# Separate step lists for ScalarE and VectorE ahead of the first expert slot of a hybrid attention and expert block

### Which function is being tuned?

```
h      = rmsnorm(concat(meta, x))
proj   = h @ w_in                       # q, k, v of two attentions, forget logits, two gates
y_a    = differential attention: 2 x 4 maps of width 64, rotary keys and queries, chunk mask
y_b    = forgetting attention: 8 heads, scores + cumulative log-sigmoid of the forget logits
h1     = x + (sigmoid(g_a) * (y_a @ w_bd) + sigmoid(g_b) * (y_b @ w_bf)) @ w_out
h2     = rmsnorm(h1)
q      = h2 @ w_pq;  s = q . subkeys    # 8 heads, two halves of 128 keys
e      = top 16 of the sums of the two top-16 lists      # 128 of 16384 experts for each token
out    = h1 + sum over e of softmax(best) * gelu(h2 . u[e]) * v[e]
```

### Which lines change?

`order` becomes a table with one list for each engine, and `run(engine, work_of)` walks through the engine's own list, then through the common list `rest` (the expert slots), which is as before. PE's list is the old one, cut to PE's steps. ACT and DVE have the same steps as before in other orders (DVE's `headT` has an instruction only for the queries, so its other ten entries are gone). No instruction, wait or buffer is changed; SP and POOL don't use the list.

Where the steps stand now, beside the diff: in the old list ACT and DVE have `xsplit k`, `split (0,k)` by turns; `own`, `norm 1`, `post 1`, `headT 0`, `split (1,0)`, `(1,1)`, `post 2`, `headT 1`, `split (1,2)`, `(1,3)`, `post 3`, `headT 2`, `norm 2`, `post 4`, `headT 3`, `zcopy`, `post 5`, `headT 4`, `forget`, `lam`, `xsplit_rows 0`, `post 6`, `headT 5`, `decay`, `post 7`, `headT 6`, `xsplit_rows 1`, `post 8`, `headT 7`, `xsplit_rows 2`, `post 9`, `headT 8`, `xsplit_rows 3`, `post 10`, `headT 9`, `score 0`, `headT 10`, `score 1`, and so on.

```
--- before.py
+++ after.py
@@ -262,55 +262,53 @@
         gathered = [sem(f"gathered{i}") for i in range(RING)]


-        order = []
-        for k in range(KD):
-            order += [("xsplit", k), ("split", (0, k))]
-
...
-        for m in range(PACKS):
-            order += [("pq", m), ("pqT", m), ("keys", m)]
-            order += [("top", m), ("choose", (m, 0)), ("choose", (m, 1))] * (m < 2) + [("h2dup", 0)] * (m == 1)
-        order += [("soft", 0), ("soft", 1)]
+        order = {
+            "PE": [
+                 ("kv", (0, 0)), ("kv", (0, 3)), ("logits", 0), ("headT", 0), ("kv", (0, 4)), ("headT", 1), ("kv", (1, 4)), ("headT", 2),
...
+                 ("h2dup", 0), ("pq", 2), ("pqT", 2), ("keys", 2), ("pq", 3), ("pqT", 3), ("keys", 3)],
+            "ACT": [
+                 ("split", (0, 0)), ("xsplit", 0), ("xsplit", 1), ("split", (0, 1)), ("xsplit", 2), ("split", (0, 2)), ("xsplit", 3), ("xsplit", 4),
+                 ("split", (0, 3)), ("split", (0, 4)), ("xsplit", 5), ("split", (0, 5)), ("xsplit", 6), ("split", (0, 6)), ("xsplit", 7),
+                 ("split", (0, 7)), ("norm", 0), ("post", 0), ("norm", 1), ("own", 0), ("split", (1, 0)), ("post", 1), ("split", (1, 1)),
+                 ("split", (1, 2)), ("split", (1, 3)), ("norm", 2), ("post", 2), ("headT", 0), ("xsplit_rows", 0), ("post", 3), ("zcopy", 0),
+                 ("headT", 1), ("post", 4), ("headT", 2), ("post", 5), ("lam", 0), ("headT", 3), ("headT", 4), ("post", 6), ("forget", 0),
+                 ("headT", 5), ("xsplit_rows", 1), ("decay", 0), ("post", 7), ("headT", 6), ("xsplit_rows", 2), ("post", 8), ("headT", 7), ("post", 9),
+                 ("headT", 8), ("post", 10), ("headT", 9), ("headT", 10), ("score", 0), ("score", 1), ("score", 2), ("score", 3), ("score", 4),
+                 ("gate_read", 0), ("score", 5), ("xsplit_rows", 3), ("PT", 0), ("score", 6), ("PT", 1), ("score", 7), ("PT", 2), ("PT", 3), ("PT", 4),
+                 ("PT", 5), ("PTm", 0), ("keys_mix", 0), ("keys_mix", 1), ("keys_mix", 2), ("keys_mix", 3), ("keys_mix", 4), ("keys_mix", 5),
+                 ("out", 0), ("keys_mix", 6), ("keys_mix", 7), ("value_diff", 0), ("ydT", 0), ("yf", 0), ("gate_read", 1), ("merge", 0), ("h2", 0),
+                 ("pq", 0), ("pqT", 0), ("pq", 1), ("pqT", 1), ("h2dup", 0), ("pq", 2), ("soft", 0), ("pqT", 2), ("pq", 3), ("soft", 1), ("pqT", 3)],
+            "DVE": [
+                 ("xsplit", 0), ("split", (0, 0)), ("xsplit", 1), ("split", (0, 1)), ("xsplit", 2), ("xsplit", 3), ("split", (0, 2)),
+                 ("split", (0, 3)), ("split", (0, 4)), ("xsplit", 4), ("split", (0, 5)), ("xsplit", 5), ("xsplit", 6), ("split", (0, 6)),
+                 ("xsplit", 7), ("split", (0, 7)), ("norm", 0), ("post", 0), ("own", 0), ("norm", 1), ("split", (1, 0)), ("post", 1),
+                 ("split", (1, 1)), ("split", (1, 2)), ("post", 2), ("split", (1, 3)), ("post", 3), ("post", 4), ("post", 5), ("lam", 0),
+                 ("forget", 0), ("post", 6), ("norm", 2), ("decay", 0), ("post", 7), ("post", 8), ("headT", 8), ("post", 9), ("post", 10),
+                 ("xsplit_rows", 0), ("score", 0), ("score", 1), ("score", 2), ("mix", 1), ("xsplit_rows", 1), ("score", 3), ("score", 4), ("mix", 3),
+                 ("score", 5), ("gate_read", 0), ("xsplit_rows", 2), ("mix", 4), ("mix", 5), ("score", 6), ("PT", 0), ("mix", 6), ("score", 7),
+                 ("PT", 1), ("PT", 2), ("mix", 7), ("PT", 3), ("PT", 4), ("xsplit_rows", 3), ("PT", 5), ("gate_read", 1), ("PTm", 0), ("keys_mix", 0),
+                 ("keys_mix", 1), ("keys_mix", 2), ("keys_mix", 3), ("keys_mix", 4), ("keys_mix", 5), ("keys_mix", 6), ("keys_mix", 7),
+                 ("value_diff", 0), ("merge", 0), ("out", 0), ("h2", 0), ("top", 0), ("choose", (0, 0)), ("choose", (0, 1)), ("top", 1),
+                 ("choose", (1, 0)), ("choose", (1, 1)), ("soft", 0), ("soft", 1)]}
+        rest = []
         for m in range(PACKS):
             for j in range(TOPK):
                 if m + 2 < PACKS and j in (4, 8):
-                    order += [("top", m + 2)] if j == 4 else [("choose", (m + 2, 0)), ("choose", (m + 2, 1)), ("soft", m + 2)]
-                order += [("dot", m * TOPK + j)]
-        order += [("final", 0)]
-
-        def run(work_of):
-            for name, a in order:
-                if name in work_of:
-                    work_of[name](a)
+                    rest += [("top", m + 2)] if j == 4 else [("choose", (m + 2, 0)), ("choose", (m + 2, 1)), ("soft", m + 2)]
+                rest += [("dot", m * TOPK + j)]
+        rest += [("final", 0)]
+
+        def run(engine, work_of):
+            for name, a in order[engine] + [(name, a) for name, a in rest if name in work_of]:
+                work_of[name](a)
+


         SCORE_KIND = [(0, 0), (0, 2), (0, 1), (0, 3), (1, 0), (1, 1), (1, 2), (1, 3)]
@@ -735,7 +733,7 @@
                     pe.wait_ge(s["pqT_ready"], PACKS)
                 dot(j)

-            run({"kv": kv, "headT": headT, "q": q, "logits": logits, "rT": rT, "score": score, "gate": gate_, "PT": PT_, "PTm": PTm_,
+            run("PE", {"kv": kv, "headT": headT, "q": q, "logits": logits, "rT": rT, "score": score, "gate": gate_, "PT": PT_, "PTm": PTm_,
                  "keys_mix": keys_mix, "value_diff": value_diff, "value_fox": value_fox, "ydT": ydT, "branch": branch,
                  "merge": merge, "out": out_, "h2": h2_, "pq": pq_, "pqT": pqT_, "keys": keys, "h2dup": h2dup_, "dot": dot_first})

@@ -949,7 +947,7 @@
                 act.wait_ge(s["dot_ready"], j + 1)
                 nc.scalar.activation(act_u[:, j:j + 1], dots[:, j:j + 1], ACT.Gelu).then_inc(s["act_ready"], 1)

-            run({"xsplit": xsplit, "own": own, "norm": norm, "split": split, "xsplit_rows": xsplit_rows, "post": post, "headT": headT,
+            run("ACT", {"xsplit": xsplit, "own": own, "norm": norm, "split": split, "xsplit_rows": xsplit_rows, "post": post, "headT": headT,
                  "zcopy": zcopy, "forget": forget, "decay": decay, "lam": lam, "score": score, "PT": PT_, "PTm": PTm_, "keys_mix": keys_mix,
                  "value_diff": value_diff, "ydT": ydT, "gate_read": gate_read, "yf": yf, "merge": merge,
                  "out": out_, "h2": h2_, "pq": pq_, "pqT": pqT_, "h2dup": h2dup_, "soft": soft, "dot": dot})
@@ -1322,7 +1320,7 @@
                 for c in COLS:
                     tt(hs[:, c], hs[:, c], bank(5)[:, c], ALU.add).then_inc(s["sum_ready"], 1)

-            run({"xsplit": xsplit, "own": own, "norm": norm, "split": split, "xsplit_rows": xsplit_rows, "lam": lam, "decay": decay, "post": post,
+            run("DVE", {"xsplit": xsplit, "own": own, "norm": norm, "split": split, "xsplit_rows": xsplit_rows, "lam": lam, "decay": decay, "post": post,
                  "headT": headT, "forget": forget, "score": score, "mix": mix, "PT": PT_, "PTm": PTm_, "keys_mix": keys_mix,
                  "value_diff": value_diff, "gate_read": gate_read, "merge": merge,
                  "out": out_, "h2": h2_, "top": top_, "choose": choose, "soft": soft, "dot": dot, "final": final})
```

More of the change, by code:

```diff
@@ L296, in build @@
-        order += [("keys_mix", f) for f in range(KD)]
-        order += [("value_diff", 0), ("value_fox", 0), ("ydT", 0), ("value_fox", 1), ("yf", 0)]
-        order += [("branch", 0), ("branch", 1), ("merge", 0), ("out", 0), ("h2", 0)]
-        for m in range(PACKS):
-            order += [("pq", m), ("pqT", m), ("keys", m)]
-            order += [("top", m), ("choose", (m, 0)), ("choose", (m, 1))] * (m < 2) + [("h2dup", 0)] * (m == 1)
-        order += [("soft", 0), ("soft", 1)]
+        order = {
+            "PE": [
+                 ("kv", (0, 0)), ("kv", (0, 3)), ("logits", 0), ("headT", 0), ("kv", (0, 4)), ("headT", 1), ("kv", (1, 4)), ("headT", 2),
+                 ("kv", (1, 0)), ("headT", 3), ("rT", 0), ("kv", (1, 1)), ("headT", 4), ("q", 0), ("headT", 5), ("kv", (1, 2)), ("headT", 6),
+                 ("kv", (1, 3)), ("headT", 7), ("headT", 8), ("headT", 9), ("gate", (0, 0)), ("score", 0), ("headT", 10), ("score", 1),
+                 ("gate", (0, 1)), ("score", 2), ("gate", (0, 2)), ("score", 3), ("gate", (0, 3)), ("score", 4), ("score", 5), ("gate", (1, 0)),
+                 ("score", 6), ("PT", 0), ("score", 7), ("gate", (1, 1)), ("PT", 1), ("PT", 2), ("gate", (1, 2)), ("PT", 3), ("PT", 4),
+                 ("gate", (1, 3)), ("PT", 5), ("PTm", 0), ("keys_mix", 0), ("keys_mix", 1), ("keys_mix", 2), ("keys_mix", 3), ("keys_mix", 4),
+                 ("keys_mix", 5), ("keys_mix", 6), ("keys_mix", 7), ("value_diff", 0), ("value_fox", 0), ("ydT", 0), ("value_fox", 1), ("branch", 0),
+                 ("branch", 1), ("merge", 0), ("out", 0), ("h2", 0), ("pq", 0), ("pqT", 0), ("keys", 0), ("pq", 1), ("pqT", 1), ("keys", 1),
+                 ("h2dup", 0), ("pq", 2), ("pqT", 2), ("keys", 2), ("pq", 3), ("pqT", 3), ("keys", 3)],
[23 more added lines that the diff above has]
```

(1 more changed line is left out.)

### What did one profiled run look like?

The page is one execution under the profiler, slowest core; times in us unless marked ns, Lnnn a source line. Parts: engine busy times, 40 slices in busy tenths (PEclk is TensorE's granted clock), DMA queues, the critical chain, the costliest instruction groups (busy, mean ns, idle before and its releaser), DMA issues.

```text
span 422.7 us, 3981 instructions; the slowest of 8 cores (416.6 to 422.7 us)
## 1 busy us (share of the span) xinstructions
PE 295.4 (70%) x1356; PEld 147.3 (35%) x1356; DVE 238.2 (56%) x600; ACT 107.7 (25%) x241; POOL 81.2 (19%) x85
## 2 busy tenths in 40 slices
PE   6994888973799699878866554636645656565664
PEld 6773666551345599832533100101100010100100
DVE  2627687577437322101496699888845555545444
ACT  4662534743525322300110403102200000000000
POOL 1000100000000000000070533863343242343000
PEclk9996989996699899989996776996575565565556
DMA  7999990299939870699579999999999999999993
GB/s 160 297 279 275 319 291 8 81 258 308 311 95 288 248 252 0 153 315 324 170 228 298 337 339 345 339 330 341 340 314 326 341 330 349 332 342 336 345 320 154
DMA packets 32922, 114.34 MB, mean 270 GB/s; under 512 B 3621, under 2 KB 4645, under 8 KB 24709
## 3 DMA queue, kind: packets, MB, share of 16 engines
q0 software_dynamic: 9360, 67.11, 47.1%
q1 hardware_dynamic: 23541, 46.96, 37.1%
HBM read 113.80 MB, written 0.26 MB: 270 GB/s over the span
## 4 chain that ended last, share of the span: by engine, by line
DMA 32%; PE 29%; DVE 19%; ACT 8%; issue 4%; SPq 3%; another core or an unknown queue 2%; POOL 1%; DVEq 0%; ACTq 0%
DMA ring<-uv,idx 29%; PE PS L480 10%; PE PS L592 4%; PE PS L729 3%; DMA xin<-x 3%; DVE dot_junk L1316 3%; PE PS L532 2%; PE PS L591 2%; SPq L370 1%; DVE ss L1057 1%; POOL ring L1379 1%; DVE x_lo L1008 1%; SPq L373 1%; PE PS L609 1%
## 5 line engine op out<-in xcount | busy, mean ns | idle before, releaser
L729 PE MATMUL PS<-ring,diag 128*64 128x512 f32 x256 | 107.0, 945 | 77.7 <-DVE diag L1305 77.7
L1379 POOL DMA_INDIRECT ring<-uv,idx x63 | 74.4, 1180 | 259.7 <-DVE idx L1242 164.5
L1316 DVE CUSTOM_DVE_ANT_0 dot_junk<-ring,h2dup 128x1024 f32<-128x1024 f32 x64 | 78.2, 1223 | 43.9 <-DMA ring<-uv,idx 43.8
L729 PEld LDWEIGHTS PS<-ring,diag 128*64 128x64 f32 x256 | 17.7, 188 | 166.3 <-DVE diag L1305 161.6
L950 ACT ACTIVATE act<-dots 128x1 f32<-128x1 f32 x64 | 13.0, 203 | 159.3 <-DVE dots L1316 159.3
L1305 DVE TENSOR_SCALAR diag<-stack,act,gate 128x64 f32<-128x64 f32 x64 | 27.7, 433 | 16.4 <-ACT act L950 16.3
L437 PE MATMUL PS<-w_hi,h_hi 128*128 128x512 f32 x64 | 26.0, 406 | 3.3 <-DVE chunk_lo L1015 3.3
L480 PE MATMUL PS<-chunk,hTo 128*64 128x512 f32 x96 | 25.3, 663 | 0.0
L439 PE MATMUL PS<-chunk_lo,h_hi 128*128 128x512 f32 x64 | 25.2, 394 | 0.0
L438 PE MATMUL PS<-w_hi,h_lo 128*128 128x512 f32 x64 | 25.2, 393 | 0.0
L480 PE MATMUL PS<-pq_chunk,h2T 128*64 128x256 f32 x128 | 16.5, 412 | 1.3 <-ACT h2dup L756 1.1
(11 more groups left out here) (243 smaller groups left out, 437.2 us busy)
## 6 DMA issues: line engine op xcount, KB each, us to landing
chunk<-w_in SPq DMA_DIRECT2D x14, 1024.0 KB, 13.9
pq_chunk<-w_pq SPq DMA_DIRECT2D x8, 1024.0 KB, 16.4
w_value<-w_in SPq DMA_DIRECT2D x4, 1024.0 KB, 18.4
out_chunk<-w_out SPq DMA_DIRECT2D x4, 1024.0 KB, 13.3
xT<-x_t SPq DMA_DIRECT2D x8, 256.0 KB, 8.0
chunk<-w_in SPq DMA_DIRECT2D x8, 256.0 KB, 7.9
xin<-x SPq DMA_DIRECT2D x4, 512.0 KB, 12.4
w_branch<-w_bd SPq DMA_DIRECT2D x2, 1024.0 KB, 8.8
```

The costliest lines, as they stand in the source:

```text
L729: ins = mm(PS[h * OWN:(h + 1) * OWN, 5 * W:6 * W], diag[:, j % 4, :], ring[j % RING][:, D + h * W:D + (h + 1) * W], start=(j == 0), stop=( ...
L1316: nc.vector.tensor_tensor_reduce(out=dot_junk, in0=ring[j % RING][:, 0:D], in1=h2dup, scale=1.0, scalar=0.0, op0=ALU.mult, op1=ALU.add, ac ...
L1379: nc.gpsimd.indirect_dma_start(ring[j % RING], None, uv, bass.IndirectOffsetOnAxis(ap=idx[:, j:j + 1], axis=0)).then_inc(gathered[j % RING ...
```

### How fast was the old version?

| | before |
|---|---|
| median of 3 runs | 422.14 us (422.01 to 422.28) |
| the profiled execution | 424.5 us |
| span of its slowest core (core 0) | 422.7 us |
| spans of the eight cores | 416.6 to 422.7 us |
| busy, share of the span: PE, DVE, ACT, POOL | 70%, 56%, 25%, 19% |
| DMA | 114.34 MB, mean 270 GB/s |

### Did it help?

Faster: a run takes 3.0% less time than it did.

The changed kernel takes **408.63 us** (median of four runs, 408.25 to 412.47) where the kernel before takes 422.21 beside it (median of four, with one run more than in the table of the time before): a ratio of 0.970, with a 95% interval of 0.963 to 0.977. The profiled execution took 408.56 us, its slowest core (core 7) spans 406.8. In some executions cores of one die run at a lower granted clock and the time is longer (436.76 us in one run of the kernel before): such runs are left out of the ratios, and where a profiled execution was one, as in `e1_old_front` and `e2_xlo_only`, stage times are read on the other die.

The account below looks back on a forecast made before the run. Transfers bind from the first gather (212.2 us to the end); before it, DVE and ACT alternating, then PE. Score 2 13.0 us earlier plus 0.65 at PTm gives 13.65, from 422.14 to 408.5 us, range 405.0 to 415.

Parts of the forecast that it names:

- Stage 0: 0 to 31 us: split (0,0) before xsplit 0 starts PE's third slice about 1.5 us later, hidden, cost 0.
- The splits: 37 to 66 us: second weight's splits and norm 2 go ahead of posts; post 2 reduces at 46.95, not 49.19.
- The forget gate: 66 to 83 us: lam first, DVE's hole of 3.83 us shrinks to 0.3; post 7 reduces 9 us earlier.
- The last posts: 83 to 102 us: x_lo leave, memset waits 1.1 us for PE's turn; last heads at 98.6, not 110.79.
- Scores: Score 1 and its gate part at upper clock: score 2 13.0 us earlier; rival, lower clock, 10.7 us, chance 0.2.
- `x_lo` in the score stage: 102 to 144 us: 5.1 us of DVE lands here; score 6 reached 1.8 us later, PT 4 0.1 late.
- `PTm`: End of the scores: the tanh no longer precedes PT 5 on ACT, so PTm is ready 0.65 us sooner.
- `ydT`: 144 to 210 us: moved Sqrt preload takes 1.28 us out of the chain; PE's 2.17 us stop may absorb it; counted 0.
- `soft`: After the first index: soft 0 delays gather 8 by at most 1.28 + 0.64 us, hidden by 2.3 us at least.
- Table loads: Three added before the first Gelu, 1.28 us each, post 7's costing 0.5; rival, dear switches, 413.6 us, chance 0.05.
- stops of ACT in the posts: Rival: stops of 3.7 us in ACT's list; one gives 412.2 us, four give 423.3; chance 0.05.
- gather 8: Rival: other transfers or gather 8 set the end; no change, 422.1 us, chance 0.03; half lost, 415.3, 0.07.

Follow-up runs that it names:

- e1_old_front: Changed kernel with ACT's and DVE's lists up to post 10 as in the kernel before; 424.33 us, ratio 0.9955 to the kernel before.
- e2_xlo_only: Kernel before with only DVE's four x_lo subtractions moved to their new places behind post 10; 426.17 us, ratio 1.0016.
- e4: Changed kernel with the second weight's splits, norm 2 and first x_hi back at their old places relative to posts 1 to 5; 419.83 us, ratio 0.9871.
- e9: Changed kernel with score 0 and the fourth x_hi, copied twice, ahead of headT 10 on ACT, lengthening PE's stop before score 1; 417.38 us, ratio 0.9805.
- e3: Changed kernel with the four x_lo back among DVE's posts and ACT's fourth x_hi ahead of post 9; 413.3 us, ratio 0.9718.
- e6: Changed kernel with both soft steps back behind the last pqT on ACT; 411.55 us, ratio 0.9674.
- e7: Changed kernel with out and the second tanh on ACT, and its bias on DVE, back where they were; 414.34 us, ratio 0.9727.

### Why the prediction came out right

**Sum.** 13.65 us were forecast, 13.6 measured in the medians, and 14.0 at `keys_mix` as means over the cores. That the medians agree to 0.1 us is in part luck: the posts gave 12.8 us at `post 10` where the replay had 12.2 (110.79 − 98.6), the clock 1.84 where 2.2 was counted, and the two misses offset each other. Pairs of profiled executions differ by 15.9 us on the first chip and 12.2 on the last, so a single pair would not have told.

**What sets the end** held: first gather to end unchanged on one chip.

**Stage 0** was put 1.5 us later and hidden. The delay is there: DVE starts the rest of the third weight slice 0.7 to 0.8 us behind ACT's start of its high part before, 2.1 to 2.8 behind it in the change. It was hidden, as forecast: the mean first square moved by −0.3 us on the first chip and by +1.3 on the last, and it waits for `xin` to land, with 0.8 to 4.5 us between the cores of one execution; `post 4` counted from that square gained in full.

**The splits** were the largest term: 6.1 us at `post 4` (64.34 − 58.2), measured 6.6 there, and 7.3 lost at `keys_mix` where e4 undid them. The row of 64.34 is DVE's on core 0 before:

```profile
64.34 0.67 DVE L1057 TENSOR_REDUCE ss<-squares 16x8 f32<-16x512 f32 x1 [0.79 <-ACT squares L825]
```

**The forget gate** came as replayed, with 0.27 and 1.21 us of DVE's waiting where 0.3 and 1.2 were forecast. **The last posts** were within 0.2 us after the shift of 1.67; the turn ahead of the memset cost 1.45, not 1.1.

**Scores.** The choice of the upper level was right, and so was its reason, that PE stands only 0.75 us there (0.78): e9 and the table of stops show that longer idle times can bring the lower level. (The prediction's sum for the lower level, 107.6, is 107.5 by its own terms.) The term was sized on core 0, where score 1 to score 2 took 5.16 us before; the mean of the cores was 4.80 and is 2.96 now, so it is worth 1.84, not 2.2. **`x_lo` in the score stage** costs PE 0.2 us (score 2 to `keys_mix` takes 25.1 us, and 24.9 in e1 and e3, where they stand among the posts), but only with the other orders of ACT and DVE (e2), which the prediction had not named as a condition.

**`PTm`**: 0.73 of waiting for the forecast 0.65, and 0.67 from score 2 to `keys_mix` (25.76 to 25.09). **`ydT`**: taken as 0 of 1.28. `keys_mix` to first gather even grew by 0.2 and 0.3 us. The wait of 1.27 for `ydT` is gone, and PE's "issue" stop behind it, 0 to 2.0 us before on the last chip, is 0.9 to 2.6 after (means 0.7 and 1.65): it took up most of what was gained. What ends it is shown by no row, so the reason that the prediction gave, a transfer, stays open. **`soft`** was hidden (e6).

**Table loads** cost no more than their 1.28 us. ACT of core 7 in the changed kernel:

```profile
74.57 0.64 ACT L852 ACTIVATE zneg<-zneg 8x528 f32<-8x528 f32 x1
75.23 1.28 ACT L853 ACT_TABLE_LOAD   x1
76.53 0.65 ACT L853 ACTIVATE zneg<-zneg 8x528 f32<-8x528 f32 x1
...
84.45 1.28 ACT L758 ACT_TABLE_LOAD   x1
85.75 0.30 ACT L758 ACTIVATE std<-ss,eps 128x8 f32<-128x8 f32 x1
```

The load starts 0.02 us after the end of the activation ahead of it, the next activation 0.02 us after the load's end. A load lies only partly in DVE's way: DVE's wait behind the one at 84.45 is 0.93 us, 0.37 at other posts, so it costs 0.56 where 0.5 was forecast. The Trainium skill (ScalarE: Activation LUTs, What ACT_TABLE_LOAD costs) counts a drain of about 1.38 us with each load. This trace shows it on neither side of a load.

Of the other rivals, stops of ACT in the posts did not come: no bracket of DVE above names more than 1.45 us. Nor did gather 8 hide the gain: it comes 19.2 to 23.3 us after the first gather, 16.5 to 23.2 before, far from the 16 us more that the prediction asked for that.

### What carries over to other kernels?

Where two engines hand work to and fro, replay both lists with the durations of one trace, and follow each moved step to what it holds on the other engine; a move that pays in one order pays nothing in another (e2). Count the idle time of TensorE ahead of a short burst, as a gain in front of it is worth more if it also closes that gap. And compare stages as means over the cores, from an event that all cores share, before a difference between two traces is given a cause.

### What did the runs show of the hardware?

A stop of PE does not bring the lower clock at one sharp length. Ahead of score 1 one of 2.84 us left six of eight cores at the upper level; the cores of e2, with stops that add up to 3.3 to 4.1 us, and of e9, with one of 4.03, all fell.

Ahead of `keys_mix` one length goes with several levels. These are the granted clocks in the windows of its first 5 us:

| | stop ahead of `keys_mix`, us | granted clock |
|---|---|---|
| change, both chips | 2.77 | 0.66 to 0.71 on 15 of 16 cores, 0.50 on one |
| e9 | 2.77 | 1.00 on six of eight, 0.66 on two |
| before, both chips | 3.50 | 0.66 on 15 of 16, 1.00 on one |
| e2, undisturbed cores | 4.04 | 0.66 to 0.71 on six of six |
| e7 | 4.04 | 0.50 on six of eight, 0.68 and 0.71 on two |

So the length of the stop alone does not set the level there. In e9 all cores had fallen at score 1 shortly before, and so had all in the kernel before, with another outcome; what decides is not shown. In e7 the 1.27 us put into the stop took about 0.6 us more of `keys_mix`; the same stop in e2 took none.
